# Turned features of the squared layers: three products 256 wide in place of one 512 wide and one 256 wide

## The chip, the cores and the metric

One core of one Trainium2 chip runs the whole program. The metric is the device time of one execution in microseconds (us).

## The reference, cut to what matters

The program computes two transformer blocks, the second of depth 2, for 256 tokens of width 1024. The change touches only the feed-forward layers of the second block, which square their hidden features:

```python
def _squared_relu_mlp(h, w1, w2):
    return jnp.square(jax.nn.relu(h @ w1)) @ w2      # h 256 x 1024, w1 1024 x 4096, w2 4096 x 1024

for layer in range(DEPTH_2):                         # DEPTH_2 = 2
    ...
    hn = _rms_norm(x, norm_ffn_pre[layer])
    x = x + _rms_norm(_squared_relu_mlp(hn, mlp_w1[layer], mlp_w2[layer]), norm_ffn_post[layer])
```

All inputs are float32.

## The kernel before

**Products in three parts.** TensorE multiplies rounded operands (a 32-bit type that the trace shows as fp32r). To keep precision, every factor is split into a high part and the rest, `w = w_hi + w_lo` and `h = h_hi + h_lo`, and a product is the sum of three: `hi*w_hi + lo*w_hi + hi*w_lo`. ScalarE makes `w_hi` from the loaded weights `w_raw` (L671), VectorE makes `w_lo` (L1250, L1256), both four units of 128 x 2048 ahead in a ring. The feature rows are kept turned (features on partitions, tokens as columns) in `hT` of shape (128, 8, 2, 256): for each of 8 slices of the 1024 features, 256 columns with the high parts (`hT_hi`) and right behind them 256 columns with the rest (`hT_lo`).

**The squared layers.** `squared_mlp` runs once per layer, over 8 chunks of 512 hidden features. A chunk has an up part (its four blocks `b` of 128 hidden features, each over 8 slices `k` of the 1024 inputs, 4 slices to a weight unit `j`) and a down part (512 hidden features into 1024 outputs, `products`, L1906). Chunk 0 is computed with tokens on partitions and turned by transposes. Chunks 1 to 7 are computed turned at once: the stationary operand is a 128 x 128 piece of the weights, the moving one is `hT`. Those products are what changes, in `up_block` (L2227 to L2246): per block and slice one product `both` (L2234), `w_hi` with all 512 columns of `hT[:, k]`, which puts `h_hi*w_hi` into columns 0 to 255 of the PSUM bank and `h_lo*w_hi` into columns 256 to 511, and one product `rest` (L2238), `w_lo` with the 256 columns of `hT_hi`, into columns 0 to 255. That is 2 layers x 7 chunks x 4 blocks x 8 slices = 448 of each. TensorE's order is up(c), then down(c-1), written out by hand; chunks 2 to 6 run in a hardware loop (L2312).

**From the banks to the down product.** Blocks go in pairs `p`. ScalarE copies columns 256 to 511 of the two banks into `sumT` in SBUF (L948, semaphore `part`), VectorE adds columns 0 to 255 to it (L1549, semaphore `summed`), then takes `max(s, 0) * s` into `hidT` (L1551, semaphore `hid`); ScalarE rounds that to `gT_hi` (L938) and VectorE takes the rest, `gT_lo` (L1558, semaphore `low`), on which the down product waits. `sumT` and `hidT` lie in `arena`, the name under which the trace shows them. TensorE may write a bank again when `summed` of the chunk before has been counted (L2294). Between these steps ScalarE and VectorE split weights; where each step stands in their lists is written out in `body` (L950 and L1561).

Of the kernel before, what the change touches and what calls it, by code (L numbers as in the profile page):

```python
# [19 lines left out]
ALU = mybir.AluOpType  # L20
ACT = mybir.ActivationFunctionType
AX = mybir.AxisListType.X

P = 128
SEQ, D = 256, 1024
TT = SEQ // P
KC = D // P
# [104 lines left out]
def block_kernel(nc, A, out):  # L132

    with ExitStack() as ctx:
        def sb(name, shape, dt=F32):
            return ctx.enter_context(nc.sbuf_tensor(name, shape, dt))

        def sem(name):
            return ctx.enter_context(nc.semaphore(name))
# [3 lines left out]
        w_hi = sb("w_hi", [P, RING, 2048], F32R)  # L143
        w_lo = sb("w_lo", [P, RING, 2048], F32R)
        x = sb("x", [P, TT, D])
        h = sb("h", [P, TT, D])
        hT = sb("hT", [P, KC, 2, SEQ], F32R)
        hT_hi, hT_lo = hT[:, :, 0, :], hT[:, :, 1, :]
# [19 lines left out]
        PS = ctx.enter_context(nc.psum_tensor("PS", [P, 8, 512], F32))  # L168
# [52 lines left out]
        class Steps:  # L221


            def __init__(self, eng, s):
                self.eng, self.s, self.n = eng, s, 0
# [126 lines left out]
        class Mlp:  # L352

            def __init__(self, name, chunks, cols, up_name, down_name, gated, rows, after):
                self.rows, self.after = rows, after
                self.summed = sem(name + "_summed")
                self.up_bank = [PS[:, 4 + (rows + t) % 4, :] for t in range(TT)]  # L360
                self.turn_bank = [PS[:, 4 + (rows + 2 + (t if gated else 1 - t)) % 4, :] for t in range(TT)]
                self.n, self.cols, self.up, self.down, self.gated = chunks, cols, up_name, down_name, gated
                self.u0 = FIRST[name]
                self.blocks = cols // P
                self.up_done = sem(name + "_up_done")
                self.part = sem(name + "_part")
                self.hid = sem(name + "_hid")
                self.turned = sem(name + "_turned")
                self.high = sem(name + "_high")
                self.low = sem(name + "_low")  # L370
# [15 lines left out]
        hidT, sumT = region(0, 4, SEQ), region(1024, 4, SEQ)  # L386

        SQUARED = {4: 0, 6: TT}

        def pair_half(p, half):  # L390

            return PS[:, 4 + 2 * p:6 + 2 * p, SEQ * half:SEQ * half + SEQ]

        def pair_rows_of(m, tile, c, p):
            at = (m.blocks if c == m.n - 1 else 0) + 2 * p
            return tile[:, at:at + 2, :]
# [256 lines left out]
        def _(act):  # L653
# [265 lines left out]
            def squared_mlp(m):  # L919
                def first_part(t):  # L920
                    if t == 0:
                        act.wait_ge(m.up_done, 1)
                    else:
                        act.wait_ge(w_used, m.u0 + 2)
                    act.activation(part_tile[:, t, :], m.up_bank[t], ACT.Relu).then_inc(m.part, 1)

                def first_high():
                    for t in range(TT):
                        act.wait_ge(m.turned, t + 1)
                        act.activation(m.rows_of(gT_hi, 0, t), m.turn_bank[t].rearrange("p (b m) -> p b m", m=P), ACT.Copy).then_inc(m.high, 1)  # L930

                def high(c, it=None):
                    for p in range(2):
                        hid, used = 2 * c + p + 1, m.u0 + 4 * c + p + 1
                        act.wait_ge(m.hid, hid if it is None else it * 2 + hid)
                        if c < m.n - 1:
                            act.wait_ge(w_used, used if it is None else it * 4 + used)
                        act.activation(pair_rows_of(m, gT_hi, c, p), hidT[:, 2 * p:2 * p + 2, :], ACT.Copy).then_inc(m.high, 1)  # L938

                def part(c, it=None):  # L940

                    for p in range(2):
                        if p == 0:
                            act.wait_ge(m.up_done, c + 1 if it is None else it + (c + 1))
                        else:
                            end = m.u0 + 4 * c
                            act.wait_ge(w_used, end if it is None else it * 4 + end)
                        act.activation(sumT[:, 2 * p:2 * p + 2, :], pair_half(p, 1), ACT.Copy).then_inc(m.part, 1)  # L948

                def body(c, it):  # L950
                    u = m.u0 + 4 * c - 2
                    split(u + 3, it)
                    high(c - 1, it)
                    split(u + 4, it)
                    part(c, it)
                    split(u + 5, it)
                    split(u + 6, it)

                split_to(m.u0 + 3)
                first_part(0)  # L960
                for t in range(TT):
                    stream_square(t)
                first_part(1)
                split_to(m.u0 + 4)
                first_high()
                split_to(m.u0 + 5)
                part(1)
                split_to(m.u0 + 8)
                with act.Fori(0, m.n - 3) as it:
                    body(2, it)  # L970
                u = m_end(m) - 6
                n["split"] = u + 3
                split_to(u + 3)
                high(m.n - 2)
                split_to(u + 4)
                part(m.n - 1)
                split_to(u + 5)
                high(m.n - 1)
                split_to(u + 6)
# [6 lines left out]
            at = 0  # L986
# [244 lines left out]
        def _(dve):  # L1231
# [300 lines left out]
            def squared_mlp(m):  # L1532
# [10 lines left out]
                def squares(c, it=None):  # L1543

                    for p in range(2):
                        pair, done = slice(2 * p, 2 * p + 2), 2 * (c - 1) + p + 1
                        part = 2 * c + p + 1
                        dve.wait_ge(m.part, part if it is None else it * 2 + part)
                        dve.tensor_tensor(sumT[:, pair, :], pair_half(p, 0), sumT[:, pair, :], ALU.add).then_inc(m.summed, 1)  # L1549
                        dve.wait_ge(m.summed, done if it is None else it * 2 + done)  # L1550
                        dve.scalar_tensor_tensor(out=hidT[:, pair, :], in0=sumT[:, pair, :], scalar=0.0, in1=sumT[:, pair, :],  # L1551
                                                 op0=ALU.max, op1=ALU.mult).then_inc(m.hid, 1)

                def low(c, it=None):
                    for p in range(2):
# [118 lines left out]
            for t in range(TT):  # L1674
                for hd in range(4):
                    cols, stat = slice(128 * hd, 128 * hd + 128), RETENTION + 4 * t + hd
                    ins = dve.scalar_tensor_tensor(out=mix[:, t, 512 + cols.start:512 + cols.stop], in0=PS[:, 2 + t, cols],
                                                   scalar=rstd[:, stat:stat + 1], in1=sil[:, t, cols], op0=ALU.mult, op1=ALU.mult)
# [207 lines left out]
        def _(pe):  # L1886
# [337 lines left out]
            def squared_mlp(m, behind=None, between=None):  # L2224
                assert m.rows == n["tb"] - 2

                def up_block(u, j, b):  # L2227

                    s = u % RING
                    for i in range(4):  # L2230
                        k, at = 4 * j + i, 512 * i + P * b

                        def both():
                            return pe.matmul(PS[:, 4 + b, :], w_hi[:, s, at:at + P], hT[:, k, :, :].rearrange("p s m -> p (s m)"),  # L2234
                                             start=k == 0, stop=k == KC - 1)

                        def rest():
                            return pe.matmul(PS[:, 4 + b, 0:SEQ], w_lo[:, s, at:at + P], hT_hi[:, k, :], start=False, stop=False)  # L2238

                        if k == 0:  # L2240
                            both()
                            mm = rest()
                        else:
                            rest()
                            mm = both()
                    return mm  # L2246

                def down_bank(t, i):
# [38 lines left out]
                def up(c, it=None):  # L2287
                    u = m.u0 + 4 * c - 2
                    for j in range(2):
                        high_ready(u + j, it)  # L2290
                        split_ready(u + j, it)
                        for b in range(4):
                            if j == 0 and b % 2 == 0:
                                summed = 2 * (c - 2) + b // 2 + 1  # L2294
                                pe.wait_ge(m.summed, summed if it is None else it * 2 + summed)
                            mm = up_block(u + j, j, b)
                            if j == 1 and b == 1:
                                mm.then_inc(m.up_done, 1)
                        mm.then_inc(w_used, 1)
# [88 lines left out]
            for c in range(KC):  # L2388
                mm = pe.transpose(PS[:, 0, GAINS * c:GAINS * (c + 1)], gain_rows[:, P * c:P * (c + 1)], ident[0:GAINS, 0:GAINS])
# [63 lines left out]
            rows = n["tb"] - 1  # L2453
# [85 lines left out]
            rows = n["tb"] - 2  # L2539
# [180 lines left out]
```

## Time and profile before

| what | value |
|---|---|
| median of 3 runs | 1025.6 us (1025.43 to 1025.67) |
| the profiled execution, time | 1025.43 us |
| its span, first to last instruction | 1023.6 us |
| TensorE busy | 1013.8 us, 99% of the span, 5178 products |
| weight loads busy | 853.3 us, 83%, 5178 loads |
| VectorE busy | 660.4 us, 65% |
| ScalarE busy | 569.6 us, 56% |
| GpSimd busy | 93.1 us, 9% |
| the chain that ended last | TensorE 96% |

The profile is of one execution. A product's own duration runs from its start to the end of its last result and overlaps the next product; what one costs in a stream is the distance from its start to the next start. A row of the timeline that merges several products (x4) gives the first start and the time to the last end. Products and weight loads are in separate rows; every product has a load of its own, also where two in a row use the same stationary piece.

### The profile page before, as it was taken

The numbers are of one execution on the slowest core, as the hardware profiler recorded it, in microseconds if no ns is written. First come the engines' busy times: TensorE is split into PE (matmuls) and PEld (weight loads), VectorE is DVE, ScalarE is ACT, GpSimd is POOL, SyncE is SP. The second block draws the span as 40 slices with busy tenths as digits, with TensorE's granted clock in tenths as the row PEclk, the third lists the DMA queues.
The fourth block names the chain that finished last, engine by engine and source line by source line (L and its number), as shares of the span: only waits on it lengthen the run. The fifth ranks groups of instructions, "written<-read, shape, count | busy, mean of one in ns | idle before, by whom it ended". The sixth has DMA issues, their size and how long they took to land.

```text
span 1023.6 us, 14335 instructions
## 1 busy us (share of the span) xinstructions
PE 1013.8 (99%) x5178; PEld 853.3 (83%) x5178; DVE 660.4 (65%) x1071; ACT 569.6 (56%) x923; POOL 93.1 (9%) x119
## 2 busy tenths in 40 slices
PE   9999999999999999999999999999999999999997
PEld 7887888888888888787888888888899888888886
DVE  5666575457556464769956776566668658666663
ACT  6567465437545454766564654545467657454541
POOL 1010010001000000300050200000050501000000
PEclk9999999999999999999999999999999999999999
DMA  9746236314545455373524555544256325655521
GB/s 347 304 166 245 83 124 225 125 44 183 196 177 202 171 206 196 124 280 112 184 117 151 198 210 201 201 173 172 85 181 209 125 83 176 238 202 184 184 82 42
DMA packets 28959, 176.81 MB, mean 173 GB/s; under 512 B 3264, under 2 KB 3888, under 8 KB 10480
## 3 DMA queue, kind: packets, MB, share of 16 engines
q1 hardware_dynamic: 26784, 170.08, 45.7%
q0 software_dynamic: 1456, 5.48, 1.5%
q10 hardware_dynamic: 672, 0.62, 0.3%
q8 instruction: 30, 0.49, 0.2%
q14 instruction: 17, 0.14, 0.0%
HBM read 174.62 MB, written 1.05 MB: 172 GB/s over the span
## 4 chain that ended last, share of the span: by engine, by line
PE 96%; DVE 1%; ACT 1%; issue 1%; POOL 0%; DVEq 0%; POOLq 0%; ACTq 0%
PE PS L1906 68%; PE PS L2234 10%; PE PS L2238 5%; PE PS L1983 3%; PE PS L2023 2%; PE PS L2040 1%; PE PS L2086 1%; PE PS L2064 1%; PE PS L2031 1%; PE PS L2494 1%; PE PS L2588 1%; PE PS L2597 1%; ACT w_hi L671 1%; PE PS L2382 0%; PE PS L2166 0%
## 5 line engine op out<-in xcount | busy, mean ns | idle before, releaser
L1906 PE MATMUL PS<-w_hi,hT 128*128 128x512 f32 (+2 forms) x1296 | 323.2, 388 | 1.4 <-ACT w_hi L671 0.7
L1256 DVE SCALAR_TENSOR_TENSOR w_lo<-w_raw,gcol,w_hi 128x512 fp32r<-128x512 f32 (+4 forms) x318 | 260.7, 880 | 92.8 <-ACT w_hi L671 91.2
L671 ACT ACTIVATE w_hi<-w_raw,gcol 128x512 fp32r<-128x512 f32 (+4 forms) x326 | 245.1, 819 | 93.9 <-PE PS L1906 66.0
L1906 PEld LDWEIGHTS PS<-w_hi,hT 128*128 128x128 f32 x1296 | 236.6, 188 | 48.8 <-issue 2.6
L1250 DVE TENSOR_TENSOR w_lo<-w_raw,w_hi 128x1024 fp32r<-128x1024 f32 x112 | 135.9, 1247 | 85.7 <-ACT w_hi L671 84.9
L671 ACT ACTIVATE w_hi<-w_raw 128x1024 fp32r<-128x1024 f32 x118 | 119.8, 1053 | 97.5 <-PE PS L1906 92.3
L1906 PE MATMUL PS<-w_lo,hT 128*128 128x512 f32 (+2 forms) x648 | 172.4, 384 | 0.1
L2234 PE MATMUL PS<-hT,w_hi 128*128 128x512 f32 x448 | 156.5, 398 | 0.0
L1906 PEld LDWEIGHTS PS<-w_lo,hT 128*128 128x128 f32 x648 | 120.4, 188 | 24.0 <-DVE w_lo L1256 0.5
L2238 PE MATMUL PS<-hT,w_lo 128*128 128x256 f32 x448 | 116.6, 281 | 0.0
L1906 PE MATMUL PS<-w_hi,gT_hi 128*128 128x512 f32 x408 | 114.7, 393 | 0.0
L1906 PE MATMUL PS<-w_lo,gT_hi 128*128 128x512 f32 x408 | 113.3, 389 | 0.0
L1906 PE MATMUL PS<-w_hi,gT_lo 128*128 128x512 f32 x408 | 113.2, 389 | 0.0
L2234 PEld LDWEIGHTS PS<-hT,w_hi 128*128 128x128 f32 x448 | 81.5, 188 | 16.2
L1906 PEld LDWEIGHTS PS<-w_hi,gT_lo 128*128 128x128 f32 x408 | 76.6, 188 | 16.2
L1906 PEld LDWEIGHTS PS<-w_lo,gT_hi 128*128 128x128 f32 x408 | 76.6, 188 | 15.9
L1906 PEld LDWEIGHTS PS<-w_hi,gT_hi 128*128 128x128 f32 x408 | 76.0, 188 | 16.2 <-issue 1.3
L2238 PEld LDWEIGHTS PS<-hT,w_lo 128*128 128x128 f32 x448 | 84.7, 189 | 4.6
L561 POOL TENSOR_SCALAR msq<-ssq 128x1 f32<-128x1 f32 (+1 forms) x24 | 11.6, 485 | 704.9 <-ACT work L757 643.8
L695 ACT ACTIVATE hT<-PS 128x512 fp32r<-128x512 f32 (+2 forms) x46 | 25.5, 583 | 40.4 <-PE PS L1983 40.4
L1278 DVE TENSOR_TENSOR hT<-PS,hT 128x512 fp32r<-128x512 f32 (+2 forms) x46 | 29.6, 670 | 27.0 <-ACT hT L695 26.8
L948 ACT ACTIVATE arena<-PS 128x512 f32<-128x512 f32 x28 | 16.8, 599 | 41.1 <-PE PS L2234 41.1
(208 smaller groups left out, 837.8 us busy)
## 6 DMA issues: line engine op xcount, KB each, us to landing
w_raw<-in_w SPq DMA_DIRECT2D x64, 1024.0 KB, 4.8
w_raw<-in_w_gu SPq DMA_DIRECT2D x22, 1024.0 KB, 4.8
w_raw<-in_w_in SPq DMA_DIRECT2D x11, 1024.0 KB, 8.3
w_raw<-in_w_dn SPq DMA_DIRECT2D x22, 512.0 KB, 4.3
w_raw<-in_w_mem_k SPq DMA_DIRECT2D x4, 1024.0 KB, 4.9
w_raw<-in_w_out SPq DMA_DIRECT2D x4, 1024.0 KB, 4.8
w_raw<-in_w_cq SPq DMA_DIRECT2D x4, 1024.0 KB, 4.8
w_raw<-in_w_mem_v SPq DMA_DIRECT2D x4, 1024.0 KB, 4.8
```

The source lines that it names most:

```text
L561: steps.link(pool.tensor_scalar(msq[:, m:m + n], ssq[:, at:at + n], 1.0 / width, EPS, ALU.mult, ALU.add))
L671: act.activation(high, source, ACT.Copy, scale=1.0 if col is None else gcol[:, col + TURNED * k:col + TURNED * k + 1])\
L695: act.activation(d, PS[:, 4 + n["tb"] % 4, 0:blocks * P].rearrange("p (b m) -> p b m", m=P), ACT.Copy).then_inc(tb_high, 1)
L948: act.activation(sumT[:, 2 * p:2 * p + 2, :], pair_half(p, 1), ACT.Copy).then_inc(m.part, 1)
L1250: ins = dve.tensor_tensor(lo, raw, hi, ALU.subtract)
L1256: ins = dve.scalar_tensor_tensor(out=lo, in0=raw, scalar=gcol[:, col + TURNED * k:col + TURNED * k + 1], in1=hi, op0=ALU.mult, op1=ALU.sub ...
L1278: dve.tensor_tensor(lo, PS[:, 4 + n["tb"] % 4, 0:blocks * P].rearrange("p (b m) -> p b m", m=P), hi.bitcast(F32), ALU.subtract).then_inc(t ...
L1906: mm = pe.matmul(bank(t, j)[:, 0:width], rows[:, kc0 + k, tok], w[:, s, at:at + width], start=begin and i == 0, stop=end and i == 2)
L1983: mm = pe.transpose(PS[0:rows, 4 + n["tb"] % 4, i * P:(i + 1) * P], src, ident[:])
L2023: mm = pe.matmul(PS[:, a.score_bank + hd % 2, c0:c1], q, k, start=i == 0, stop=i == len(pairs) - 1)
L2234: return pe.matmul(PS[:, 4 + b, :], w_hi[:, s, at:at + P], hT[:, k, :, :].rearrange("p s m -> p (s m)"), start=k == 0, stop=k == KC - 1)
L2238: return pe.matmul(PS[:, 4 + b, 0:SEQ], w_lo[:, s, at:at + P], hT_hi[:, k, :], start=False, stop=False)
```

## The change

`up_block` makes three products of 256 columns per block and slice, `w_hi` with `hT_hi`, `w_hi` with `hT_lo` and `w_lo` with `hT_hi`, all into columns 0 to 255 of the bank. The sum over the two halves then stands in PSUM. ScalarE reads columns 0 to 255 and applies max(., 0) on the way (`Relu` in place of `Copy`); VectorE squares `sumT` in one instruction where it had two. The semaphore `summed` is gone: TensorE waits for `part` of the chunk before in its place, and VectorE waits for `low` of the chunk before, its own earlier instruction.

```diff
@@ class Mlp
-                self.summed = sem(name + "_summed")
@@
-        def pair_half(p, half):
-            return PS[:, 4 + 2 * p:6 + 2 * p, SEQ * half:SEQ * half + SEQ]
+        def pair_of(p):
+            return PS[:, 4 + 2 * p:6 + 2 * p, 0:SEQ]
@@ ScalarE, part(c)
-                        act.activation(sumT[:, 2 * p:2 * p + 2, :], pair_half(p, 1), ACT.Copy).then_inc(m.part, 1)
+                        act.activation(sumT[:, 2 * p:2 * p + 2, :], pair_of(p), ACT.Relu).then_inc(m.part, 1)
@@ VectorE, squares(c)
-                        dve.tensor_tensor(sumT[:, pair, :], pair_half(p, 0), sumT[:, pair, :], ALU.add).then_inc(m.summed, 1)
-                        dve.wait_ge(m.summed, done if it is None else it * 2 + done)
-                        dve.scalar_tensor_tensor(out=hidT[:, pair, :], in0=sumT[:, pair, :], scalar=0.0, in1=sumT[:, pair, :],
-                                                 op0=ALU.max, op1=ALU.mult).then_inc(m.hid, 1)
+                        dve.wait_ge(m.low, part - 2 if it is None else it * 2 + part - 2)
+                        dve.tensor_tensor(hidT[:, pair, :], sumT[:, pair, :], sumT[:, pair, :], ALU.mult).then_inc(m.hid, 1)
@@ TensorE, up_block
-                        def both():
-                            return pe.matmul(PS[:, 4 + b, :], w_hi[:, s, at:at + P], hT[:, k, :, :].rearrange("p s m -> p (s m)"),
-                                             start=k == 0, stop=k == KC - 1)
-
-                        def rest():
-                            return pe.matmul(PS[:, 4 + b, 0:SEQ], w_lo[:, s, at:at + P], hT_hi[:, k, :], start=False, stop=False)
-
-                        if k == 0:
-                            both()
-                            mm = rest()
-                        else:
-                            rest()
-                            mm = both()
+                        for kind, (w, rows) in enumerate(((w_hi, hT_hi), (w_hi, hT_lo), (w_lo, hT_hi))):
+                            mm = pe.matmul(PS[:, 4 + b, 0:SEQ], w[:, s, at:at + P], rows[:, k, :],
+                                           start=(k, kind) == (0, 0), stop=(k, kind) == (KC - 1, 2))
@@ TensorE, up(c)
-                                summed = 2 * (c - 2) + b // 2 + 1
-                                pe.wait_ge(m.summed, summed if it is None else it * 2 + summed)
+                                part = 2 * (c - 1) + b // 2 + 1
+                                pe.wait_ge(m.part, part if it is None else it * 2 + part)
```

The start of a chunk's up part on TensorE, in the hardware loop. Before, a wide product (L2234) and a narrow one (L2238) alternate:

```order
L2234 MATMUL PS<-hT,w_hi 128x512 [waits mlp0_summed]
L2238 MATMUL PS<-hT,w_lo 128x256 x2
L2234 MATMUL PS<-hT,w_hi 128x512
L2238 MATMUL PS<-hT,w_lo 128x256
L2234 MATMUL PS<-hT,w_hi 128x512
L2238 MATMUL PS<-hT,w_lo 128x256
L2234 MATMUL PS<-hT,w_hi 128x512 x2
```

With the change, the same place (the new `up_block` is L2229):

```order
L2229 MATMUL PS<-hT,w_hi 128x256 [waits mlp0_part]
L2229 MATMUL PS<-hT,w_hi 128x256
L2229 MATMUL PS<-hT,w_lo 128x256
L2229 MATMUL PS<-hT,w_hi 128x256 x2
L2229 MATMUL PS<-hT,w_lo 128x256
L2229 MATMUL PS<-hT,w_hi 128x256 x2
L2229 MATMUL PS<-hT,w_lo 128x256
```

Two products per slice with 768 moving columns have become three with the same 768; the wait stands at the same place, on another semaphore.

VectorE before, at the squares of a chunk in straight code (L1250 and L1256 split weights):

```order
L1250 TENSOR_TENSOR w_lo<-w_raw,w_hi 128x1024 [waits w_high] x2
L1549 TENSOR_TENSOR arena<-PS,arena 128x512 [waits mlp0_part]
L1551 SCALAR_TENSOR_TENSOR arena<-arena 128x512 [waits mlp0_summed]
L1549 TENSOR_TENSOR arena<-PS,arena 128x512 [waits mlp0_part]
L1551 SCALAR_TENSOR_TENSOR arena<-arena 128x512 [waits mlp0_summed]
L1256 SCALAR_TENSOR_TENSOR w_lo<-w_raw,gcol,w_hi 128x512 [waits w_high] x8
```

and with the change:

```order
L1248 TENSOR_TENSOR w_lo<-w_raw,w_hi 128x1024 [waits w_high] x2
L1547 TENSOR_TENSOR arena<-arena 128x512 [waits mlp0_low,mlp0_part] x2
L1254 SCALAR_TENSOR_TENSOR w_lo<-w_raw,gcol,w_hi 128x512 [waits w_high] x8
```

Four instructions of a chunk have become two. ScalarE's, GpSimd's and SyncE's lists keep their instructions and places.

## Rows read from the trace of the kernel before

**Rows 1.** The page: part 1 (busy time), TensorE and clock by slice

```profile
PE 1013.8 (99%) x5178; PEld 853.3 (83%) x5178; DVE 660.4 (65%) x1071; ACT 569.6 (56%) x923; POOL 93.1 (9%) x119
...
PE   9999999999999999999999999999999999999997
...
PEclk9999999999999999999999999999999999999999
```

**Rows 2.** Waits of TensorE, the longest, over the whole span

```profile
PE PS L2382 <- DVE gT_hi L1614: 1.5, 1, 1.5
PE PS L1906 <- ACT w_hi L671: 0.7, 1, 0.7
```

**Rows 3.** Groups by shape, TensorE (count, busy us, mean ns, idle before)

```profile
L2234 PE MATMUL PS<-hT,w_hi 128*128 128x512 f32 x448 | 156.5, 398 | 0.0
L2238 PE MATMUL PS<-hT,w_lo 128*128 128x256 f32 x448 | 116.6, 281 | 0.0
```

**Rows 4.** TensorE timeline, a chunk of layer 0 (start, duration, engine, line, tiles)

```profile
707.40 0.39 PE L2234 MATMUL PS<-hT,w_hi 128*128 128x512 f32 x1
707.62 0.40 PE L2238 MATMUL PS<-hT,w_lo 128*128 128x256 f32 x2
...
714.91 0.40 PE L2234 MATMUL PS<-hT,w_hi 128*128 128x512 f32 x1
715.14 0.28 PE L2238 MATMUL PS<-hT,w_lo 128*128 128x256 f32 x1
715.26 0.40 PE L2234 MATMUL PS<-hT,w_hi 128*128 128x512 f32 x1
...
718.67 1.09 PE L1906 MATMUL PS<-w_hi,gT_hi 128*128 128x512 f32 x4
```

**Rows 5.** TensorE timeline, last chunk of layer 1: first product of up, of down

```profile
984.48 0.39 PE L2234 MATMUL PS<-hT,w_hi 128*128 128x512 f32 x1
...
995.75 1.09 PE L1906 MATMUL PS<-w_hi,gT_hi 128*128 128x512 f32 x4
```

**Rows 6.** Timeline of TensorE: products 512 wide

```profile
721.41 1.07 PE L1906 MATMUL PS<-w_hi,gT_hi 128*128 128x512 f32 x4
...
723.22 1.07 PE L1906 MATMUL PS<-w_lo,gT_hi 128*128 128x512 f32 x4
```

**Rows 7.** Timeline of TensorE: L2588, keys of the latent attention, 256 wide

```profile
773.54 0.63 PE L2588 MATMUL PS<-hT,w_hi 128*128 128x256 f32 x4
...
774.25 0.64 PE L2588 MATMUL PS<-hT,w_hi 128*128 128x256 f32 x4
...
776.41 0.40 PE L2597 MATMUL PS<-w_hi,hT 128*128 128x512 f32 x1
```

**Rows 8.** Timeline of TensorE: L2465, 256 wide, weights of 80 columns

```profile
444.17 2.03 PE L2465 MATMUL PS<-hT,w_hi 128*80 128x256 f32 x16
...
446.97 0.40 PE L1906 MATMUL PS<-w_hi,hT 128*128 128x512 f32 x1
```

**Rows 9.** Timeline of TensorE: transposes, 128 wide

```profile
737.74 1.04 PE L1983 MATMUL PS<-ident,x 128*128 128x128 f32 x8
```

**Rows 10.** Timeline of TensorE: scores of a head, plain float32 operands

```profile
199.33 1.89 PE L2023 MATMUL PS<-arena 128*128 128x256 f32 x8
201.06 0.49 PE L2031 MATMUL PS<-ident,work 128*128 128x128 f32 x3
```

**Rows 11.** Timeline of ScalarE, end of the last chunk of layer 0

```profile
718.87 0.60 ACT L948 ACTIVATE arena<-PS 128x512 f32<-128x512 f32 x1 [2.22 <-PE PS L2234]
...
721.26 1.14 ACT L938 ACTIVATE gT_hi<-arena 128x512 fp32r<-128x512 f32 x2
```

**Rows 12.** Timeline of VectorE, the same stretch

```profile
719.50 0.69 DVE L1549 TENSOR_TENSOR arena<-PS,arena 128x512 f32<-128x512 f32 x1 [1.41 <-ACT arena L948]
720.23 0.69 DVE L1551 SCALAR_TENSOR_TENSOR arena<-arena 128x512 f32<-128x512 f32 x1
...
723.10 1.29 DVE L1558 TENSOR_TENSOR gT_lo<-arena,gT_hi 128x512 fp32r<-128x512 f32 x2
```

More of the change, by code:

```diff
@@ L1545, in squares @@
                     for p in range(2):
-                        pair, done = slice(2 * p, 2 * p + 2), 2 * (c - 1) + p + 1
-                        part = 2 * c + p + 1
+                        pair, part = slice(2 * p, 2 * p + 2), 2 * c + p + 1
                         dve.wait_ge(m.part, part if it is None else it * 2 + part)
-                        dve.tensor_tensor(sumT[:, pair, :], pair_half(p, 0), sumT[:, pair, :], ALU.add).then_inc(m.summed, 1)
-                        dve.wait_ge(m.summed, done if it is None else it * 2 + done)
-                        dve.scalar_tensor_tensor(out=hidT[:, pair, :], in0=sumT[:, pair, :], scalar=0.0, in1=sumT[:, pair, :],
-                                                 op0=ALU.max, op1=ALU.mult).then_inc(m.hid, 1)
+                        dve.wait_ge(m.low, part - 2 if it is None else it * 2 + part - 2)
+                        dve.tensor_tensor(hidT[:, pair, :], sumT[:, pair, :], sumT[:, pair, :], ALU.mult).then_inc(m.hid, 1)
                 def low(c, it=None):
```

## The prediction

> **What bounds the kernel now.** I read the page first. TensorE is busy 99% of the span, and its granted clock is in the top tenth in every slice, that is the 2.4 GHz level, where a column takes 0.417 ns [rows 1]. Next the waits: the longest of TensorE is 1.5 us, at the start, the next 0.7 us [rows 2]. No engine or transfer holds it up in the squared layers, so time is won or lost only through how fast TensorE gets through its own list. The question is then one of pace: what does a slice (one block, one k) cost as two products, and what as three?
>
> The groups by shape give the counts: 448 wide products (L2234) and 448 narrow ones (L2238), with no idle time before either [rows 3]. Their mean durations (398 and 281 ns) must not be added, since products overlap. The distance between starts is what counts. In the timeline the up part of a chunk begins at 707.40 and the first product of the down part at 718.67: 11.27 us for 32 slices, 352 ns for each [rows 4]. Inside a slice the wide product takes about 0.23 us to the next start and the narrow one 0.12 [rows 4]. The last chunk of the second layer takes the same 11.27 us, from 984.48 to 995.75 [rows 5]. Fourteen chunks (two layers of seven) make 14 x 11.27 = **157.8 us**, which the change replaces.
>
> **The change on TensorE.** The moving columns stay 768 per slice, 320 ns at 0.417 ns each. So 32 of the 352 ns are the cost of having two products, and the change has three. 448 products 512 wide become 896 that are 256 wide, beside the 448 narrow ones that stay in kind: 1344 in all, one more product and one more weight load per slice.
>
> How fast do narrow products go when nothing but narrow ones follow each other? The squared layers don't show it (two in a row at most), but the keys of the latent attention do: L2588 has the same operands, `hT` moving 256 columns wide, `w_hi` and `w_lo` in 128 x 128 pieces standing, hi, lo and hi again into 256 columns of a bank. From 773.54 to 776.41 there are 24 products in 2.87 us: **119.6 ns** each, and after the first six 120.0 (18 in 2.16 us) [rows 7]. So a slice becomes 3 x 119.6 = 359 ns and the whole 1344 x 119.6 ns = 160.7 us. The difference is 160.7 - 157.8 = **+2.9 us**. At 120.0 ns it would be +3.5.
>
> A second way to the same number: products 512 wide follow each other at (723.22 - 721.41) / 8 = 226 ns [rows 6], 13 above their 213 ns of columns; the narrow ones of L2588 also stand 13 above their 107. With 13 per product a slice of three costs 320 + 39 = 359 ns. The pair of before is dearer than this way of counting says (352, not 346), and I don't know why; that 6 ns might go, or stay, with the change, and it is as large as the difference sought.
>
> **The bounds of this term.** From below: the transposes (L1983), 128 columns wide with a load of 128 columns each, lie 8 in 1.04 us; less about 0.27 for the last one's own duration (the narrow products' mean is 0.281, [rows 3]) that is 0.77 / 7 = 110 ns [rows 9]. Their columns take only 53 ns, so something other than columns, I suppose the load, sets 110, and narrow products can hardly be faster: 1344 x 0.110 = 147.8 us, or -10.0. From above: the scores of a head (L2023), also 256 wide, come 8 in 1.73 us, 216 ns each [rows 10]; that would be +132 us. They have plain float32 operands (`arena`), though, and L2588 excludes it for these. Between, L2465 has products 256 wide whose standing piece has 80 columns only: 24 from 444.17 to 446.97, 116.7 ns [rows 8]. I take L2588, which has form, width and operands alike, and keep 110 and 120.6 (L2588 with 1 ns more) as ends.
>
> The Trainium skill ("TensorE: Matmul & The Clock Gate", Back-to-back issue gap) gives a product a fixed cost of about 2.5 ns beside its columns. By that rule the change costs 448 x 2.5 ns = +1.1 us, an estimate from the page, which I would not be able to tell from no change. The rows don't agree with the page: both widths stand 13 ns above their columns here [rows 6, 7].
>
> **The change elsewhere.** ScalarE: 28 instructions of 0.60 us keep their size and place, with `Relu` for `Copy` [rows 11]; nothing. The first chunk's `Relu` runs in the same stretch. VectorE: per pair, 0.69 us of adding and 0.69 of squaring become one of 0.69; 28 x 0.69 = 19.3 us of its 660 us disappear [rows 12]. It gives TensorE nothing, as TensorE doesn't wait for VectorE there [rows 2]. What hides it: after the last chunk's up part, at 718.67, TensorE first has 36 products (about 226 ns each, 8.2 us, to 726.8) before it waits for the first pair's rest, and VectorE ends the second pair's at 723.10 + 1.29 = 724.4 [rows 4, 12]. The chain from ScalarE's copy at 718.87 through the sum at 719.50, the square and the rounding at 721.26 [rows 11, 12] gets shorter by about 0.7 us and its margin grows; the weight splits on the same two engines can start a little earlier, but are not waited for. Should that cover go, the shorter chain would be worth 0.7 us per chunk at most.
>
> **The new waits.** TensorE's wait for `part` is for ScalarE's read of the chunk before. Where it stood for `summed`, the sum came after that read, so the wait ends sooner than it did; the second read starts 0.20 us after the up part ends [rows 4, 11], and a down part of 48 x 226 ns = 10.9 us lies before the next write into these banks. Nothing is queued up behind it. VectorE's wait for `low` is for an instruction that stands ahead of it in its own list with at least one weight split between: nothing. No transfer, and no instruction of GpSimd or SyncE, is moved; what changes there is only the length of TensorE's program.
>
> **Sum.** 1025.43 + 2.9 = 1028.3 us for the profiled execution; the median of the runs is 0.2 above that execution, so **1028.5 us**. Within 0.2% (2.05 us) I call it no change, about what a measurement of this kernel can tell. The boundary of slower lies at (157.8 + 2.05) / 1344 = 118.9 ns per product, that of faster at 115.9.
>
> **The rivals.**
>
> *Narrow products pace themselves at 116 to 118.9 ns, no change.* L2465 shows 116.7, the first six of L2588 (773.54 to 774.25) 118, and the narrow product between wide ones takes 0.12 [rows 4, 7, 8]. Against it: L2588 settles at 120.0 and stays there for 18 products, and chunks have 96 in a row. At 116.7 the whole is 156.8 us, -1.0, and the time 1024.6; at 118 it is 158.6, +0.8, 1026.4. Chance 0.28.
>
> *Faster: the mixture of widths was what cost, and two loads of the same piece in a row are cheap.* Two of the three products of a slice now have the same `w_hi` piece standing, which L2588 never has, and the 6 ns of before that no single width shows [rows 4, 6] would go. Then each product comes near the floor of 110 ns of the transposes [rows 9]: at 110 the time is 1015.6, at 114 (153.2 us, -4.6) it is 1021.0. It decides below 115.9. Against it: in L1906 two products in a row also share the standing piece, and their distance of 226 ns shows nothing of that [rows 6], though there a load hides behind 512 columns in any case. Chance 0.13.
>
> *A load no longer hides.* If the weight load could not run beside a product in flight, each of the 448 new ones would lie bare. A transpose is 110 - 53 = 57 ns above its columns [rows 9], which makes 448 x 57 ns = +25.5 us and 1051. The Trainium skill (the same page, Part 3, The mechanism) says that a load overlaps with a product in flight only where it goes to another group of rows of the array, and these use all of them. The 13 ns above the columns at both widths [rows 6, 7] speak against it, since all 128 columns of a piece are loaded for each. Chance 0.01.
>
> *A new wait,* ScalarE's read or the rounding coming late for TensorE at every chunk: 14 x 0.7 us = +9.8, 1035. The margins above leave little for it: 0.02.
>
> **How the numbers follow.** The forecast (118.9 to 120.6 ns) has 0.56, with a range of its own from 1027.6 to 1029.9 (1344 x 120.6 ns = 162.1 us, +4.3). Slower: 0.56 + 0.01 + 0.02 = 0.59; same: 0.28; faster: 0.13. The range reaches down through the case of no change, to 116.5 ns (156.6 us, -1.2, so 1024.4), and up to 1029.9. What is left out is the faster case, nearly whole, and the two last ones, a bit under 0.2.
>
> **What would show it.** The start-to-start distance of L2229 over a chunk's 96 products: 11.48 us from the first product to the first of L1901 if I am right, under 11.4 if the first rival is, near 11.0 or below if the second. TensorE's count must be 5178 + 448 = 5626 products, VectorE's 1071 - 28 = 1043 instructions, with its busy time down by some 19 us. The down parts must keep their 226 ns and TensorE's waits their size. I am wrong if the chunk's up part has idle time ahead of L2229, or if time moves outside the fourteen chunks.

## The result and the profile after

| | before | after |
|---|---|---|
| median, same chips | 1025.36 us (11 runs, 1024.87 to 1026.14) | 1028.45 us (11 runs, 1028.15 to 1029.04) |
| ratio to before | | 1.0032, 95% interval 1.0024 to 1.0040 |
| span of the profiled execution | 1023.6 us | 1026.9 us |
| TensorE busy, products | 1013.8 us, 5178 | 1017.2 us, 5626 |
| VectorE busy, instructions | 660.4 us, 1071 | 642.1 us, 1043 |

The change makes the kernel 3.1 us slower. The page of the changed kernel, parts 1 and 2:

```profile
span 1026.9 us, 15221 instructions
...
PE 1017.2 (99%) x5626; PEld 877.1 (85%) x5626; DVE 642.1 (63%) x1043; ACT 568.5 (55%) x923; POOL 93.0 (9%) x119
...
PE   9999999999999999999999999999999999999997
...
PEclk9999999999999999999999999999999999999999
```

TensorE is still the engine that is busy throughout, at the same granted clock [rows 1]; it has 448 products more. VectorE has 18 us less to do, and the span is longer all the same. TensorE's longest waits in the changed kernel are what they were [rows 2], but for the 0.7 us on `w_hi`, which is down to 0.2:

```profile
PE PS L2367 <- DVE gT_hi L1609: 1.5, 1, 1.5
PE PS L1978 <- DVE h L1464: 0.4, 1, 0.4
...
PE PS L1901 <- ACT w_hi L669: 0.2, 1, 0.2
```

The three products of a slice, as groups by shape (the counterpart of [rows 3]; no idle time before either):

```profile
L2229 PE MATMUL PS<-hT,w_hi 128*128 128x256 f32 x896 | 162.0, 283 | 0.0
...
L2229 PE MATMUL PS<-hT,w_lo 128*128 128x256 f32 x448 | 126.8, 283 | 0.0
```

And the timeline of TensorE over the last chunk of layer 0, to be read against [rows 4] and [rows 6]:

```profile
707.70 1.07 PE L1901 MATMUL PS<-w_lo,gT_hi 128*128 128x512 f32 x4
708.61 0.40 PE L2229 MATMUL PS<-hT,w_hi 128*128 128x256 f32 x2
708.84 0.28 PE L2229 MATMUL PS<-hT,w_lo 128*128 128x256 f32 x1
708.96 0.40 PE L2229 MATMUL PS<-hT,w_hi 128*128 128x256 f32 x2
709.20 0.28 PE L2229 MATMUL PS<-hT,w_lo 128*128 128x256 f32 x1
...
720.00 0.28 PE L2229 MATMUL PS<-hT,w_lo 128*128 128x256 f32 x1
720.12 1.09 PE L1901 MATMUL PS<-w_hi,gT_hi 128*128 128x512 f32 x4
721.05 1.07 PE L1901 MATMUL PS<-w_hi,gT_lo 128*128 128x512 f32 x4
721.96 1.07 PE L1901 MATMUL PS<-w_lo,gT_hi 128*128 128x512 f32 x4
```

From 708.61 to 720.12 the 96 products take 11.51 us, 119.9 ns each; a slice repeats every 0.36 us. The down part behind it keeps its pace: (721.96 - 721.05) / 4 = 227 ns, and the first four products a little more, 0.93 us, as before. The last chunk of the second layer, against [rows 5]:

```profile
987.51 0.40 PE L2229 MATMUL PS<-hT,w_hi 128*128 128x256 f32 x2
...
999.03 1.09 PE L1901 MATMUL PS<-w_hi,gT_hi 128*128 128x512 f32 x4
```

11.52 us where it was 11.27. Fourteen times 0.24 us is +3.4 us, and the span grew by 3.3. The traces can be set side by side more closely. The first product that changed starts at 573.56 before and at 573.22 after. From there to the down product behind the last up part of layer 0 it is 145.11 us before (573.56 to 718.67) and 146.90 after (573.22 to 720.12), +1.79. Layer 1 (850.64 to 995.75, and 852.13 to 999.03) gives the same +1.79. So the two layers took 3.6 us more, and the stretch ahead of them was 0.3 us shorter in this execution, which has the smaller wait for `w_hi` [rows 2]. That 0.3 us is less than executions of one kernel differ among themselves (1024.87 to 1026.14 us), so I put nothing of it down to the change.

What became of the chain from the banks to the down product, on ScalarE, the counterpart of [rows 11]:

```profile
720.32 0.60 ACT L946 ACTIVATE arena<-PS 128x512 f32<-128x512 f32 x1 [2.28 <-PE PS L2229]
720.81 2.00 ACT L669 ACTIVATE w_hi<-w_raw 128x1024 fp32r<-128x1024 f32 x2
722.71 1.14 ACT L936 ACTIVATE gT_hi<-arena 128x512 fp32r<-128x512 f32 x2
```

and on VectorE, the counterpart of [rows 12]:

```profile
718.07 0.69 DVE L1547 TENSOR_TENSOR arena<-arena 128x512 f32<-128x512 f32 x1
720.95 0.69 DVE L1547 TENSOR_TENSOR arena<-arena 128x512 f32<-128x512 f32 x1 [2.19 <-ACT arena L946]
721.90 2.36 DVE L1248 TENSOR_TENSOR w_lo<-w_raw,w_hi 128x1024 fp32r<-128x1024 f32 x2 [0.26 <-ACT w_hi L669]
724.18 1.29 DVE L1553 TENSOR_TENSOR gT_lo<-arena,gT_hi 128x512 fp32r<-128x512 f32 x2
```

One square (L1547) of 0.69 us per pair has taken the place of sum and square. But the rounding (L936) starts 2.59 us after the end of the up part, at 722.71 against 720.12, exactly as before (721.26 against 718.67): ScalarE puts 2.00 us of weight splitting (L669) between its read and the rounding, and the chain never waited for the square. The last step, L1553, ends 5.35 us after the up part where L1558, its counterpart, ended 5.72 after. Ahead of it VectorE has a weight split of its own, which before started 2.16 us after the up part:

```profile
720.83 2.35 DVE L1250 TENSOR_TENSOR w_lo<-w_raw,w_hi 128x1024 fp32r<-128x1024 f32 x2
```

Now it starts 1.78 us after (721.90), and VectorE has sat idle for 0.26 us before it until ScalarE's `w_hi` was there. Of the 0.69 us saved on the pair, 0.4 us reach the end of the chain.

### The profile page after: what moved, and what is told of

Its sections match the earlier page's. It is cut to its first block, busy times and chain, and to the rows that moved or that the text cites. A ratio compares the mean times of both kernels' runs of the same rounds, so it can differ in the third digit from the quotient of the medians.

```text
span 1026.9 us, 15221 instructions
## 1 busy us (share of the span) xinstructions
PE 1017.2 (99%) x5626; PEld 877.1 (85%) x5626; DVE 642.1 (63%) x1043; ACT 568.5 (55%) x923; POOL 93.0 (9%) x119
## 4 chain that ended last, share of the span: by engine, by line
PE 96%; DVE 1%; ACT 1%; issue 1%; POOL 0%; DVEq 0%; POOLq 0%; ACTq 0%
PE PS L1901 68%; PE PS L2229 16%; PE PS L1978 3%; PE PS L2018 2%; PE PS L2035 1%; PE PS L2081 1%; PE PS L2059 1%; PE PS L2026 1%; PE PS L2479 1%; PE PS L2573 1%; PE PS L2582 1%; ACT w_hi L669 1%; PE PS L2161 0%; PE PS L2367 0%; PE PS L2071 0%
## 5 line engine op out<-in xcount | busy, mean ns | idle before, releaser
L669 ACT ACTIVATE w_hi<-w_raw,gcol 128x512 fp32r<-128x512 f32 (+4 forms) x326 | 244.6, 818 | 95.4 <-PE PS L1901 65.2
L669 ACT ACTIVATE w_hi<-w_raw 128x1024 fp32r<-128x1024 f32 x118 | 119.6, 1052 | 98.2 <-PE PS L1901 92.7
L2229 PE MATMUL PS<-hT,w_hi 128*128 128x256 f32 x896 | 162.0, 283 | 0.0
L2229 PEld LDWEIGHTS PS<-hT,w_hi 128*128 128x128 f32 x896 | 140.6, 192 | 1.1
L2229 PE MATMUL PS<-hT,w_lo 128*128 128x256 f32 x448 | 126.8, 283 | 0.0
L2229 PEld LDWEIGHTS PS<-hT,w_lo 128*128 128x128 f32 x448 | 85.9, 192 | 0.0
L1547 DVE TENSOR_TENSOR arena<-arena 128x512 f32<-128x512 f32 x28 | 19.4, 692 | 35.6 <-ACT arena L946 35.4
```

The lines of the kernel that those rows point to most:

```text
L669: act.activation(high, source, ACT.Copy, scale=1.0 if col is None else gcol[:, col + TURNED * k:col + TURNED * k + 1])\
L1547: dve.tensor_tensor(hidT[:, pair, :], sumT[:, pair, :], sumT[:, pair, :], ALU.mult).then_inc(m.hid, 1)
L2229: mm = pe.matmul(PS[:, 4 + b, 0:SEQ], w[:, s, at:at + P], rows[:, k, :], start=(k, kind) == (0, 0), stop=(k, kind) == (KC - 1, 2))
```

## The experiments

The theory is that the effect is TensorE's pace alone: a product 256 wide costs 120 ns in a stream of such products, and all that is won on VectorE lies under cover. Each run's pace is read from the first product of an up part to the first product of the down part behind it, as above; rows are of TensorE's timeline (start, duration, engine, line, tiles).

### Three products, the rest as before

```diff
-   def both():
-       return pe.matmul(PS[:, 4 + b, :], w_hi[:, s, at:at + P], hT[:, k, :, :].rearrange("p s m -> p (s m)"), ...)
-   def rest():
-       return pe.matmul(PS[:, 4 + b, 0:SEQ], w_lo[:, s, at:at + P], hT_hi[:, k, :], start=False, stop=False)
+   for half, w, rows in ((0, w_hi, hT_hi), (1, w_hi, hT_lo), (0, w_lo, hT_hi)):
+       mm = pe.matmul(PS[:, 4 + b, SEQ * half:SEQ * half + SEQ], w[:, s, at:at + P], rows[:, k, :],
+                      start=(k, half) == (0, 0) and w is w_hi, stop=k == KC - 1 and w is w_lo)
```

> Three products 256 wide per slice as in the change, but h_lo*w_hi goes into columns 256 to 511 of the bank, and ScalarE and VectorE do what they did before (copy, sum, square, the semaphore of the sum). Theory: the change's whole effect is TensorE's pace, 120 ns per narrow product, so this lasts as long as the change, 3.0 to 3.6 us above before, an up part of 11.51 us per chunk. Rival (the changed eviction and waits give or take something, or writing one bank range three times costs something): nearer to before, or over 1 us away from the change.

Measured: 1028.6 us against 1025.26, ratio 1.0035 (1.0021 to 1.0049).

```profile
920.20 0.40 PE L2234 MATMUL PS<-hT,w_hi 128*128 128x256 f32 x2
...
931.71 0.63 PE L1906 MATMUL PS<-w_hi,gT_hi 128*128 128x512 f32 x2
```

11.51 us per up part. With VectorE's sum, its semaphore and the second column range all in place, the slowdown is whole. So it comes from the three products, not from the other half of the change.

### The standing piece changes every time

```diff
-   for kind, (w, rows) in enumerate(((w_hi, hT_hi), (w_hi, hT_lo), (w_lo, hT_hi))):
+   for kind, (w, rows) in enumerate(((w_hi, hT_hi), (w_lo, hT_hi), (w_hi, hT_lo))):
```

> The change, with the order of the three products w_hi*h_hi, w_lo*h_hi, w_hi*h_lo, so that the standing piece changes at every product within a slice. Theory: a load costs the same whether its piece stood before or not; 120 ns per product, +3.0 to +3.6 us to before as the change. Rival (two loads of the same piece in a row are cheaper or dearer than others): a distance from the change of 896 or 448 times some ns, over 1 us.

Measured: 1028.7 us against 1025.26, ratio 1.0037 (1.0023 to 1.0050).

```profile
920.26 0.28 PE L2229 MATMUL PS<-hT,w_hi 128*128 128x256 f32 x1
...
931.77 0.40 PE L1901 MATMUL PS<-w_hi,gT_hi 128*128 128x512 f32 x1
```

11.51 us again. Two loads of the same piece in a row are neither cheaper nor dearer than others, as far as the 11.51 us of 96 products can tell.

### More work for VectorE

```diff
@@ squares(c), ahead of the square that counts
+   for spare in range(2):
+       dve.scalar_tensor_tensor(out=region(6144 + 1024 * (2 * spare + p), 2, SEQ), in0=sumT[:, pair, :], scalar=0.0,
+                                in1=sumT[:, pair, :], op0=ALU.max, op1=ALU.mult)
```

> The kernel before, with two more squares of 0.69 us on VectorE per pair, written to unused memory ahead of the one that counts: 28 x 1.38 = 39 us more work for VectorE, twice what the change takes away. Theory (VectorE's part of the chain is hidden): no change, within 0.5 us of before. Rival (the shorter chain of the change was worth something and hides a larger loss of TensorE): slower by up to 14 x 2 x 1.4 = 39 us.

Measured: 1025.17 us against 1025.26, ratio 1.0001 (0.9991 to 1.0010). VectorE's groups by shape show the added squares (L1552) beside the one that counts (L1554), and TensorE's timeline the up part:

```profile
L1552 DVE SCALAR_TENSOR_TENSOR arena<-arena 128x512 f32<-128x512 f32 x56 | 36.2, 688 | 1.0
...
L1554 DVE SCALAR_TENSOR_TENSOR arena<-arena 128x512 f32<-128x512 f32 x28 | 19.1, 683 | 0.0
```

```profile
918.61 0.39 PE L2237 MATMUL PS<-hT,w_hi 128*128 128x512 f32 x1
...
929.88 1.09 PE L1909 MATMUL PS<-w_hi,gT_hi 128*128 128x512 f32 x4
```

36 us more on VectorE, and the up part lasts 11.27 us as before. More work of this size on this chain is free. The first experiment had shown the other side: with VectorE's sum kept the time was that of the change, so 18 us less work bought nothing.

### Runs of four of one width

The remaining question was the 6 ns per slice that the pair of before costs above a wide and a narrow product taken singly.

```diff
-   for i in range(4):
-       k, at = 4 * j + i, 512 * i + P * b
...
+   for wide in ((True, False) if j == 0 else (False, True)):
+       for i in range(4):
+           k, at = 4 * j + i, 512 * i + P * b
+           if wide:
+               mm = pe.matmul(PS[:, 4 + b, :], w_hi[:, s, at:at + P], hT[:, k, :, :].rearrange("p s m -> p (s m)"),
+                              start=k == 0, stop=k == KC - 1)
+           else:
+               mm = pe.matmul(PS[:, 4 + b, 0:SEQ], w_lo[:, s, at:at + P], hT_hi[:, k, :], start=False, stop=False)
```

> The kernel before, same products, but within a block and weight unit the four wide ones stand together and the four narrow ones together, wide first in unit 0 and last in unit 1. Theory (alternating widths is what makes the pair of before cost 352 ns): a slice costs 226 + 120 = 346 ns, less 6 ns x 448 = 2.7 us than before, 11.08 us per chunk, 1022.7 us. Rival (a wide product that streams hT costs 232 to 235 ns by itself, whatever its neighbours): a slice costs 353 to 355 ns, no change or up to 1 us slower than before.

Measured: 1024.54 us against 1025.26, ratio 0.9994 (0.9985 to 1.0003), too close to call by the times. The up part of one chunk:

```profile
916.71 1.07 PE L2234 MATMUL PS<-hT,w_hi 128*128 128x512 f32 x4
917.62 0.64 PE L2237 MATMUL PS<-hT,w_lo 128*128 128x256 f32 x4
918.09 1.09 PE L2234 MATMUL PS<-hT,w_hi 128*128 128x512 f32 x4
919.02 0.63 PE L2237 MATMUL PS<-hT,w_lo 128*128 128x256 f32 x4
919.49 1.09 PE L2234 MATMUL PS<-hT,w_hi 128*128 128x512 f32 x4
...
927.91 0.63 PE L1906 MATMUL PS<-w_hi,gT_hi 128*128 128x512 f32 x2
```

It lasts 11.20 us, 350 ns per slice, between the two expectations of 346 and 353. The first four wide products take 0.91 us (227 ns each), the next four, after narrow ones, 0.93 (232 ns). In the trace fewer changes of width save something; it isn't settled by this run alone whether `hT` as the moving side costs more.

### Two wide products

```diff
-   pe.matmul(PS[:, 4 + b, 0:SEQ], w_lo[:, s, at:at + P], hT_hi[:, k, :], ...)
+   pe.matmul(PS[:, 4 + b, :], w_lo[:, s, at:at + P], hT[:, k, :, :].rearrange("p s m -> p (s m)"), ...)
```

> The kernel before with its narrow product widened: w_lo also meets all 512 columns of hT, so a slice is two products 512 wide and adds the term of the two rests. Theory (a wide product costs 226 ns whatever it moves, and dearer only for some products after a narrow one): 453 ns per slice, 448 x 101 = +45 us. Rival (moving hT costs 233 or more per wide product): 466 or more, +51 us or more.

Measured: 1070.11 us against 1025.07 (one execution), 45.0 us more.

```profile
924.45 0.39 PE L2234 MATMUL PS<-hT,w_hi 128*128 128x512 f32 x1
...
938.96 0.61 PE L1906 MATMUL PS<-w_hi,gT_hi 128*128 128x512 f32 x2
```

14.51 us for 64 wide products, 226.7 ns each. Moving `hT` costs no more than moving weights: where no narrow product stands between, there is nothing above 227. That settles the question of the run before: the surplus belongs to the mixture of widths.

### Longer runs

Here `up_run` makes four products of one width for a block and a unit; the lists say which blocks and widths follow each other.

```diff
+   runs = (((0, 1, 2, 3), True), ((0, 1, 2, 3), False)) if j == 0 else (
+       ((0, 1), False), ((0, 1), True), ((2, 3), True), ((2, 3), False))
+   for blocks, wide in runs:
+       for b in blocks:
...
+           mm = up_run(u + j, j, b, wide)
+           if j == 1 and b == 1 and wide:
+               mm.then_inc(m.up_done, 1)
```

> The kernel before with its products in longer runs of one width: in unit 0 of an up part the 16 wide ones of the four blocks, then the 16 narrow ones; in unit 1 eight narrow and eight wide of blocks 0 and 1, then eight wide and eight narrow of blocks 2 and 3. Theory (each change from narrow to wide costs the next few products some 25 to 30 ns together): near 32 x 226.7 + 32 x 120 = 11.10 us per chunk plus 0.06, 1.6 to 2.2 us less than before and below the run with runs of four. Rival (as slow in long runs, so not the neighbours): as the run with runs of four, 0.7 to 1.0 us less than before. If ScalarE's later reads matter, slower than before.

Measured: 1023.18 us against 1025.07, ratio 0.9981 (0.9972 to 0.9990).

```profile
916.87 3.79 PE L2234 MATMUL PS<-hT,w_hi 128*128 128x512 f32 x16
920.49 3.04 PE L2237 MATMUL PS<-hT,w_lo 128*128 128x256 f32 x24
923.37 3.82 PE L2234 MATMUL PS<-hT,w_hi 128*128 128x512 f32 x16
927.02 1.11 PE L2237 MATMUL PS<-hT,w_lo 128*128 128x256 f32 x8
927.97 0.86 PE L1906 MATMUL PS<-w_hi,gT_hi 128*128 128x512 f32 x3
```

The up part takes 11.10 us. The 24 narrow products in the middle take 2.88 us, 120 ns each; the first 16 wide ones 226 ns (3.62 us), the 16 after narrow ones 228 (3.65 us). The work is the same as before, only its order is new, and it is faster than both kernels, clear of the interval.

### Half a piece to load

```diff
-   mm = pe.matmul(PS[:, 4 + b, 0:SEQ], w[:, s, at:at + P], rows[:, k, :],
+   mm = pe.matmul(PS[0:64, 4 + b, 0:SEQ], w[:, s, at:at + 64], rows[:, k, :],
```

> The changed kernel with standing pieces of 64 columns in place of 128 in its three products (hidden features 64 to 127 of every block are left out). The moving side is untouched. If the 13 ns above the columns come from loading the piece (the 80-column pieces of L2465 cost 116.7 ns), the product costs about 113 ns and the fourteen up parts 1344 x 7 ns = 9 us less than in the change. If they are a fixed cost of a product, 120 ns and no change.

Measured: 1020.32 us (one execution).

```profile
914.38 0.40 PE L2229 MATMUL PS<-hT,w_hi 128*64 128x256 f32 x2
...
925.27 0.40 PE L1901 MATMUL PS<-w_hi,gT_hi 128*128 128x512 f32 x1
```

10.89 us for 96 products, 113.4 ns each. Of the 13.3 ns above the columns half are gone with half of the piece: they are not a fixed cost of a product but go with the columns of the standing piece, about 0.1 ns for each. I call them the load's share. That name is argued, not shown: a piece of 64 columns is loaded faster, but its product also writes 64 partitions of PSUM in place of 128, and no run here takes the two apart.

### Fewer columns to move

```diff
-   mm = pe.matmul(PS[:, 4 + b, 0:SEQ], w[:, s, at:at + P], rows[:, k, :],
+   mm = pe.matmul(PS[:, 4 + b, 0:192], w[:, s, at:at + P], rows[:, k, 0:192],
```

> The changed kernel with 192 of the 256 tokens moved in each of the three products (tokens 192 to 255 left out), loads untouched. If a product costs its columns and 13 ns at any width: 80 + 13 = 93 ns, 36 us less than the change. If loads of 128 columns cannot follow each other faster than about 110 ns (transposes, 128 wide, stood at 110), 110 ns and 13 us less.

Measured: 1017.33 us (one execution).

```profile
912.13 0.36 PE L2229 MATMUL PS<-hT,w_hi 128*128 128x192 f32 x2
...
922.83 0.41 PE L1901 MATMUL PS<-w_hi,gT_hi 128*128 128x512 f32 x1
```

10.70 us, 111.5 ns each, where 93 would have done for the columns and the 13 ns. A floor stands at about 111 ns, just below the 120 of a product 256 wide.

### Both

```diff
-   mm = pe.matmul(PS[:, 4 + b, 0:SEQ], w[:, s, at:at + P], rows[:, k, :],
+   mm = pe.matmul(PS[0:64, 4 + b, 0:192], w[:, s, at:at + 64], rows[:, k, 0:192],
```

> The changed kernel with pieces of 64 columns and 192 tokens moved. With 128 columns loaded and 192 moved the distance was 112 ns. Theory (that floor is the time of a load, which halves with its columns): 80 + 6.7 = 87 ns, 1344 x 33 = 44 us less than the change. Rival (a fixed floor of about 110 ns per product): 110 to 113 ns, 9 to 13 us less.

Measured: 986.84 us (one execution).

```profile
909.80 0.34 PE L2229 MATMUL PS<-hT,w_hi 128*64 128x192 f32 x2
...
918.30 0.41 PE L1901 MATMUL PS<-w_hi,gT_hi 128*128 128x512 f32 x1
```

8.50 us, 88.5 ns each, near the 87 of the theory. The floor fell with the columns of the standing piece. The records of the loads themselves (count, busy us, mean ns, idle before), with 128 columns in the run before and with 64 in this one, fit a load as its cause:

```profile
L2229 PEld LDWEIGHTS PS<-hT,w_hi 128*128 128x128 f32 x896 | 137.1, 192 | 1.1
```

```profile
L2229 PEld LDWEIGHTS PS<-hT,w_hi 128*64 128x64 f32 x896 | 100.8, 135 | 1.8
```

The records overlap one another, as those of products do. 64 columns less shorten a load's record by 57 ns, 0.9 ns per column, and the floor of 111.5 ns is 0.87 ns for each of its 128 columns. That is two numbers agreeing; here too the smaller piece also halves what is written.

### Alternating widths with half pieces

```diff
-   pe.matmul(PS[:, 4 + b, :], w_hi[:, s, at:at + P], hT[:, k, :, :].rearrange("p s m -> p (s m)"), ...)
-   pe.matmul(PS[:, 4 + b, 0:SEQ], w_lo[:, s, at:at + P], hT_hi[:, k, :], ...)
+   pe.matmul(PS[0:64, 4 + b, :], w_hi[:, s, at:at + 64], hT[:, k, :, :].rearrange("p s m -> p (s m)"), ...)
+   pe.matmul(PS[0:64, 4 + b, 0:SEQ], w_lo[:, s, at:at + 64], hT_hi[:, k, :], ...)
```

> The kernel before, wide and narrow alternating, with standing pieces of 64 columns (hidden features 64 to 127 of every block left out). Theory (both the 13 ns and what alternating widths costs come from the load of 128 columns, which nearly fills a narrow product's time): the pair costs its 320 ns of columns and twice 6.7 ns, 333 ns per slice, 448 x 19 = 8.5 us less than before. Rival (alternating costs something by itself): 339 ns, 6 us less.

Measured: 1020.33 us (one execution).

```profile
914.24 0.40 PE L2234 MATMUL PS<-hT,w_hi 128*64 128x512 f32 x1
...
925.20 0.62 PE L1906 MATMUL PS<-w_hi,gT_hi 128*128 128x512 f32 x2
```

10.96 us, 342.5 ns per slice, above both expectations (333 and 339). A narrow product with a 64-column piece takes 113.4 ns. A wide one was not measured by itself: at 213.3 + 6.7 = 220 ns, an assumption, alternating would still cost some 9 ns per pair, and if the half piece saved a wide product nothing (226.7 ns), some 2. Either way the theory's 333 ns isn't reached, and shorter loads don't make the surplus go away altogether; how large it is here stays open.

## Why the prediction was right

**The pace of a narrow product.** The term of the sum was 1344 x 119.6 ns, from the keys of the latent attention [rows 7]. Measured is 119.9 over a chunk, which is the 120.0 that I had read from L2588 after its first six products. The whole went up by 14 x 0.24 = 3.4 us where +2.9 stood in the sum; most of the 0.5 us too little comes from counting L2588's first six, which a chunk of 96 has only once. The predicted median was 1028.5, the measured one is 1028.45. That they meet so closely is luck: the sum was 0.5 us too low, its base 0.2 us too high (before has a median of 1025.36 in the larger set of runs), and the rest lies within what executions differ. The mechanism and the size, +3.1 us measured against +2.9, were right by working.

**The base.** 11.27 us per chunk and fourteen of them was right, with one thing that the prediction doesn't mention: the first of each layer's seven is in two parts with transposes (L2267) between them, in layer 0 2.81 and 8.47 us, and with the change 2.87 and 8.71. That is +0.30 us where the other chunks have +0.24. That nothing else moves was right within what executions differ.

**Products cost 13 ns above their columns.** Right in size at both widths, and wrong where the prediction calls them the cost of having two products, as if each had it whatever its piece: half a piece halved it. This also explains L2465, the row that carried the first rival [rows 8]: its pieces have 80 columns, and 106.7 + 13.3 x 80 / 128 is 115.0, near the 116.7 that it shows. It was no evidence of a faster pace for this kernel.

**The floor.** The 110 ns of the transposes, taken as the lower bound, is a floor of 111.5 ns for these operands. The second rival (faster) needed the narrow products to fall to it; at 256 columns the columns and the load's share come to 120, above the floor. Its other condition, that loading the same piece twice is cheap, was tested and is false.

**The 6 ns of the pair.** I had left open whether they stay. They went, as the second rival had it: three equal products cost 3 x 120, without surplus. Had the pair cost 226.7 + 120.0 = 346.7 ns, the change would have been 5.9 us slower, not 3.4. The step was right in the sum because the sum set the whole pair against the measured pace of L2588.

**VectorE and ScalarE.** Costed at nothing, rightly. The text said, though, that the chain would get shorter by about 0.7 us; it got shorter by 0.37. ScalarE's rounding was never waiting for the square, and VectorE's split behind it is held by ScalarE's `w_hi`. 28 x 0.69 = 19.3 us off VectorE measured as 18.3.

**A load that no longer hides, and a new wait.** Neither is there: 120 ns per product with 448 more loads, and no idle time ahead of L2229.

**What stays open.** Why alternating widths costs about 6 ns per pair, and how much it costs with half pieces (2 or 9 ns, by what a wide product with such a piece takes alone). Shown is that it goes with the mixture of widths, not with the operands, and that longer runs take nearly all of it away. Open too is whether the 13.3 ns are the load itself or the partitions written, which shrink with the piece.

## What to carry to other kernels

On an engine that is busy throughout, columns moved are not the whole price of a product: count the loads too, and take the pace from a stream of the same shape elsewhere in the trace, with the same size of standing piece. Splitting a wide product to spare another engine work costs the load's share each time, and buys nothing if that engine isn't waited for. Where wide and narrow products have to be mixed, put them in long runs of one width; here that was worth 1.9 us of 1025.

## What the runs showed of the hardware

I had not expected that the 13.3 ns above the columns of a product follow the columns of the standing piece: 120.0 ns with 128 columns loaded and 256 moved, 113.4 with 64 loaded, and 226.7 with 128 loaded and 512 moved. Nor that a floor of 111.5 ns, seen when 192 columns are moved and most likely the time of a load, lies so close beneath a product 256 wide. After narrow products, the next four wide ones took 0.93 us in place of 0.91, also across the border into the down part.

The Trainium skill ("TensorE: Matmul & The Clock Gate", Back-to-back issue gap) gives 2.5 ns above the columns as the gap of a product by itself, and says that this leaves out the load. With a load for every product 13.3 ns stand here, and the effect was 3.4 us over the fourteen chunks where the prediction's estimate from the 2.5 ns was 1.1. The page's sentence that a load overlaps with products in flight only for another group of rows (Part 3, The mechanism) does not hold here: 64 products 512 wide with 64 full loads between them took 226.7 ns each, 213.3 of which are columns. The same section also names a load into a background buffer of weights as one that can be pulled ahead; the 226.7 ns would fit that, and no run here shows the buffer.
